# Convolution input of the first block: ten of twelve weight units as seven half-size products

### Which function is being tuned?

```python
def modulated_residual(x, c, g, w_mod, b_mod, fn):
    shift, scale, gate = ada_params(c, w_mod, b_mod)
    h = rms_norm(x, g) * (1 + scale) + shift
    return x + gate * fn(h)

def short_conv_mixer(h, w_in, conv_w, w_out):      # h: (1, 256, 1024), w_in: (1024, 3072)
    b_gate, c_gate, u = jnp.split(h @ w_in, 3, axis=-1)
    v = c_gate * u
    conv = lax.conv_general_dilated(               # causal, width 3, one filter a channel
        v, conv_w.astype(v.dtype)[:, None, :], window_strides=(1,),
        padding=[(CONV_WIDTH - 1, 0)], dimension_numbers=('NWC', 'WIO', 'NWC'),
        feature_group_count=v.shape[-1])
    return (b_gate * conv) @ w_out
```

### What was edited?

The weight tiles are reordered (`CONV_ORDER`): the first eight pairs hold the two factors of one channel tile each, the last four pairs the gates. Units 0 and 11 stay as 16 matmuls of 128x256. Units 1 to 10 go through `Seven`: 28 matmuls of 128x128, with four 128x512 sums of weight quarters, four sums of token quarters once, and five 128x128 additions a unit on VectorE; ScalarE copies one product a unit and the upper left quarter. VectorE multiplies and convolves the tile of unit u-1 at the start of its turn for unit u, and multiplies by the gates two tiles a unit as these come; the last two gates are read in PSUM. The gated result stays in `tmp`, and the out projection reads it there. The last operation of the stage on VectorE is the gate of output 23, and two modulation units follow that output on TensorE. `Seven` gets two hooks for where its quarters are written; the other stages keep their places.

```diff
--- before.py
+++ after.py
@@ -723,14 +723,33 @@
                     dve.tensor_tensor(k.X[:, i - 1, LAT], k.X[:, i - 1, LAT], Y[:, i - 1, 0:S], ALU.add).then_inc(out_ready.sem, 1)
 
 
+CONV_ORDER = [o for i in range(8) for o in (16 + i, 8 + i)] + list(range(8))
+
+
 def stage_conv_in(k, ada, pre):
 
+
     nc = k.nc
-    n_out = 24
+    n_out, h, units = 24, S // 2, 12
     Z = k.W[:, 0:n_out * S].rearrange("p (o t) -> p o t", o=n_out)
     tmp = k.W[:, n_out * S:n_out * S + 8 * S].rearrange("p (o t) -> p o t", o=8)
-    p = Plan([i // KD for i in range(n_out * KD)], ada.units)
+    p = Plan([i // KD for i in range(n_out * KD)], ada.units, seven=units - 1)
     unit_done, out_done, signals, total = p.unit_done, p.out_done, p.signals, p.total
+    done = {("C21", 0): 8, ("C12", 0): 8, ("first", 0): 2}
+    for n, name in enumerate(("S1", "S3", "S2", "S4")):
+        done[name, 1] = n + 1
+    for n, name in enumerate(("T1", "T3", "T2", "T4")):
+        done[name, 0] = n + 5
+    n = 8
+    for u in range(1, units - 1):
+        for name, v in [("U2", u), ("U3", u), ("C22", u)] + \
+                [(x, u + 1) for x in ("S1", "S3", "S2", "S4")] * (u + 2 < units) + [("C21", u), ("C12", u)]:
+            n += 1
+            done[name, v] = n
+        done["x1", u], done["first", u] = 2 * u + 1, 2 * u + 2
+    seven = Seven(k, p, k.H[:, :, LAT], S, (n_out + 8) * S, done)
+    seven.top = lambda u: Z[:, CONV_ORDER[2 * u], h:S]
+    seven.bottom = lambda u: Z[:, CONV_ORDER[2 * u + 1], :]
     with nc.Block() as block:
         @block.sync
         def _(sp):
@@ -743,43 +762,79 @@
         @block.tensor
         def _(pe):
             pre.tensor(pe)
-
-            def before(o):
-                if o >= 4:
-                    pe.wait_ge(k.act.sem, k.act.at(o - 3))
-            gemm(k, pe, n_out, KD, lambda kk: k.H[:, kk, LAT], lambda o: k.ps[:, o % 4, 0:S], before, signals,
+            gemm(k, pe, 2, KD, lambda kk: k.H[:, kk, LAT], lambda o: k.ps[:, o, 0:S], lambda o: None, signals,
                  plan=p, ada=ada, ready=pre.ready)
+
+            def first_free(u):
+                pe.wait_ge(k.act.sem, k.act.at(done["first", u - 1]))
+
+            def sums_done(u):
+                pe.wait_ge(k.dve.sem, k.dve.at(done["S4", u] if u > 1 else done["T4", 0]))
+            for u in range(1, units - 1):
+                seven.products(pe, u, first_free, sums_done)
+                for place, v in p.beside(u):
+                    ada.unit(pe, place, v)
+            gemm(k, pe, 2, KD, lambda kk: k.H[:, kk, LAT], lambda o: k.ps[:, 4 + o, 0:S], lambda o: None, signals,
+                 first=(n_out - 2) * KD, plan=p, ada=ada)
 
         @block.scalar
         def _(act):
             pre.scalar(act)
-            for o in range(n_out):
+            for o in range(2):
                 act.wait_ge(k.mm.sem, k.mm.at(out_done[o]))
-                act.activation(Z[:, o, :], k.ps[:, o % 4, 0:S], ACT.Copy).then_inc(k.act.sem, 1)
+                act.activation(Z[:, CONV_ORDER[o], :], k.ps[:, o, 0:S], ACT.Copy).then_inc(k.act.sem, 1)
+            for u in range(1, units - 1):
+                seven.copy_first(act, u)
+                seven.product_done(act, u, seven.P2)
+                act.activation(Z[:, CONV_ORDER[2 * u], 0:h], seven.bank(seven.FIRST), ACT.Copy).then_inc(k.act.sem, 1)
 
         @block.vector
         def _(dve):
             pre.vector(dve)
+            seven.sums(dve, 1)
+            for kk in range(KD):
+                pre.ready(dve, kk)
+            seven.tokens(dve)
             link = Link(k.dvel, dve)
-            for i in range(8):
-                dve.wait_ge(k.act.sem, k.act.at(17 + i))
+
+            def outputs(u):
+                dve.wait_ge(k.act.sem, k.act.at(done["first", u]))
+                dve.wait_ge(k.dve.sem, k.dve.at(done["C12", u]))
+
+            def convolve(i):
+                outputs(i)
                 v, y = Z[:, 16 + i, :], tmp[:, i, :]
                 w = lambda j: k.v("conv_w", j * 8 + i)
                 link(dve.tensor_tensor(v, v, Z[:, 8 + i, :], ALU.mult))
                 link(dve.tensor_scalar(y, v, w(2), None, ALU.mult))
                 link(dve.scalar_tensor_tensor(y[:, 1:S], v[:, 0:S - 1], w(1), y[:, 1:S], ALU.mult, ALU.add))
                 link(dve.scalar_tensor_tensor(y[:, 2:S], v[:, 0:S - 2], w(0), y[:, 2:S], ALU.mult, ALU.add))
-            dve.wait_ge(k.mm.sem, k.mm.at(out_done[n_out - 1]))
-            for i in range(8):
-                link.mark(dve.tensor_tensor(k.H[:, i, LAT], tmp[:, i, :], Z[:, i, :], ALU.mult))
+
+            def gated(u):
+                outputs(u)
+                for i in (2 * u - 16, 2 * u - 15):
+                    link.mark(dve.tensor_tensor(tmp[:, i, :], tmp[:, i, :], Z[:, i, :], ALU.mult))
+
+            for u in range(1, units - 1):
+                convolve(u - 1) if u <= 8 else gated(u - 1)
+                seven.early(dve, u)
+                if u + 2 < units:
+                    seven.sums(dve, u + 1)
+                seven.late(dve, u)
+            gated(units - 2)
+            for o in range(2):
+                dve.wait_ge(k.mm.sem, k.mm.at(out_done[n_out - 2 + o]))
+                link.mark(dve.tensor_tensor(tmp[:, 6 + o, :], tmp[:, 6 + o, :], k.ps[:, 4 + o, 0:S], ALU.mult))
             link.close()
     k.mm.base += total
-    k.act.base += n_out
+    k.act.base += done["first", units - 2]
+    k.dve.base += n
     k.dma.base += 32
     k.unit += len(p.order)
-
-
-def stage_out_residual(k, gate, rms, finish=None):
+    return tmp
+
+
+def stage_out_residual(k, x, gate, rms, finish=None):
 
     nc = k.nc
     unit_done, out_done, signals, total = plan([i // KD for i in range(8 * KD)])
@@ -795,7 +850,7 @@
                     finish.tensor(pe)
                 if o >= 4:
                     pe.wait_ge(k.dve.sem, k.dve.at(o - 3))
-            gemm(k, pe, 8, KD, lambda kk: k.H[:, kk, LAT], lambda o: k.ps[:, o % 4, 0:S], before, signals)
+            gemm(k, pe, 8, KD, lambda kk: x[:, kk, :], lambda o: k.ps[:, o % 4, 0:S], before, signals)
 
         @block.vector
         def _(dve):
@@ -847,6 +902,8 @@
         self.S = [take(4 * WIDE).rearrange("p (s n) -> p s n", s=4) for _ in range(2)]
         self.x1, self.u2, self.u3, self.c12 = ([take(h), take(h)] for _ in range(4))
         self.up = [take(n), take(n)]
+        self.top = lambda u: self.c12[u % 2]
+        self.bottom = lambda u: self.up[u % 2]
 
     def quarter(self, u):
         w = self.k.ring[:, self.k.slot(self.plan.at(u)), :]
@@ -924,15 +981,15 @@
         dve.tensor_tensor(self.u3[u % 2], self.bank(self.SEVENTH), self.u2[u % 2], ALU.add).then_inc(k.dve.sem, 1)
         dve.wait_ge(k.dve.sem, k.dve.at(done["U3", u]))
         self.product_done(dve, u, self.P5)
-        dve.tensor_tensor(self.up[u % 2][:, h:2 * h], self.bank(self.FIFTH), self.u3[u % 2], ALU.add).then_inc(k.dve.sem, 1)
+        dve.tensor_tensor(self.bottom(u)[:, h:2 * h], self.bank(self.FIFTH), self.u3[u % 2], ALU.add).then_inc(k.dve.sem, 1)
 
     def late(self, dve, u):
 
         k, h = self.k, self.h
         self.product_done(dve, u, self.P4)
-        dve.tensor_tensor(self.up[u % 2][:, 0:h], self.bank(self.SEVENTH), self.u2[u % 2], ALU.add).then_inc(k.dve.sem, 1)
+        dve.tensor_tensor(self.bottom(u)[:, 0:h], self.bank(self.SEVENTH), self.u2[u % 2], ALU.add).then_inc(k.dve.sem, 1)
         self.product_done(dve, u, self.P3)
-        dve.tensor_tensor(self.c12[u % 2], self.bank(self.FIFTH), self.u2[u % 2], ALU.add).then_inc(k.dve.sem, 1)
+        dve.tensor_tensor(self.top(u), self.bank(self.FIFTH), self.u2[u % 2], ALU.add).then_inc(k.dve.sem, 1)
 
 
 def stage_swiglu(k, i, ada, pre, rms, finishes):
@@ -3521,17 +3578,17 @@
     rms = beside(10240)
     stage_start(k, first, rms)
     finish_alone(k, finish1(k, first, 0, k.W[:, 0:WIDE]))
-    stage_conv_in(k, second, norm1(k, 0, rms))
+    x = stage_conv_in(k, second, norm1(k, 0, rms))
     finish = finish1(k, second, 1, k.W[:, 0:WIDE], late=0)
     rms = beside(10240)
-    stage_out_residual(k, gate(0), rms, finish)
+    stage_out_residual(k, x, gate(0), rms, finish)
     pre, rms = norm1(k, 1, rms), beside(6144)
     rows = k.W[:, 15360:15360 + WIDE]
     stage_swiglu(k, 1, Several(third, fourth, fifth), pre, rms,
                  [finish1(k, third, 2, rows), finish1(k, fourth, 3, rows), finish2(k, fifth, 0, rows)])
     stage_attention(k, norm1(k, 2, rms))
     rms = beside(10240)
-    stage_out_residual(k, gate(2), rms)
+    stage_out_residual(k, k.H[:, :, LAT], gate(2), rms)
     moe = Moe(k)
     stage_router(k, moe, norm1(k, 3, rms))
     unit0 = stage_experts(k, moe, gate(3))
@@ -3613,7 +3670,7 @@
     q, kx, v = np.split(i["attn_w_qkv"][0], 3, axis=1)
     pad64 = lambda w: np.pad(w, ((0, 0), (0, 64)))
     first = wide_units(i["mod_w"][0, 0])
-    parts = [first[0:8], woven(units(tiles(i["conv_w_in"][0])), wide_units(i["mod_w"][0, 1]), first[8:12]), units(tiles(i["conv_w_out"][0])),
```

(1 more changed line is left out.)

### What does the profiler show before the change?

The page is one execution under the profiler, slowest core; times in us unless marked ns, Lnnn a source line. Parts: engine busy times, 40 slices in busy tenths (PEclk is TensorE's granted clock), DMA queues, the critical chain, the costliest instruction groups (busy, mean ns, idle before and its releaser), DMA issues. The chain is left out here.

```text
span 3434.3 us, 54420 instructions
## 1 busy us (share of the span) xinstructions
PE 3189.5 (93%) x24210; PEld 1926.6 (56%) x24210; DVE 995.1 (29%) x2185; ACT 593.8 (17%) x1336; POOL 225.3 (7%) x198
## 2 busy tenths in 40 slices
PE   7999996899999999989988999999898888888998
PEld 4788784633323332254765544444544777777887
DVE  0255115311100110023064233420313555461560
ACT  1010012210000000032144200000202343432100
POOL 0000000000000000000032100000000223131000
PEclk9999998899999999979989899999798989998999
DMA  9778841169988889922002133333211000004340
GB/s 365 280 281 326 326 176 65 56 265 377 377 352 344 341 360 376 390 77 74 2 1 98 49 123 146 119 127 121 80 50 58 14 21 17 14 3 180 120 155 13
DMA packets 88492, 577.04 MB, mean 168 GB/s; under 512 B 9536, under 2 KB 15936, under 8 KB 20672
## 3 DMA queue, kind: packets, MB, share of 16 engines
q1 hardware_dynamic: 84800, 568.27, 42.4%
q10 hardware_dynamic: 3456, 5.24, 0.4%
HBM read 567.19 MB, written 6.29 MB: 167 GB/s over the span
## 5 line engine op out<-in xcount | busy, mean ns | idle before, releaser
L267 PE MATMUL ps<-H,ring 128*128 128x256 f32 (+1 forms) x2928 | 909.4, 473 | 19.3 <-ACT H L557 8.9
L267 PEld LDWEIGHTS ps<-H,ring 128*128 128x128 f32 x2928 | 567.4, 195 | 361.1 <-issue 309.5
L267 PE MATMUL ps<-W,ring 128*128 128x256 f32 (+1 forms) x1488 | 470.3, 477 | 11.3 <-DVE W L2858 8.0
L1706 PE MATMUL ps<-ring,W 128*32 128x512 f32 (+1 forms) x2816 | 474.1, 596 | 1.7 <-ACT H L1766 1.7
L267 PEld LDWEIGHTS ps<-W,ring 128*128 128x128 f32 x1488 | 284.6, 193 | 199.2 <-issue 172.3
L1706 PEld LDWEIGHTS ps<-ring,W 128*32 128x32 f32 (+1 forms) x2816 | 136.6, 123 | 288.1 <-issue 285.5
L1730 PE MATMUL ps<-ring,W 128*64 128x512 f32 (+1 forms) x1408 | 240.1, 598 | 0.0
L1988 DVE SCALAR_TENSOR_TENSOR W<-ps,vec,W 128x189 f32<-128x189 f32 (+3 forms) x396 | 173.3, 438 | 14.0
L1730 PEld LDWEIGHTS ps<-ring,W 128*64 128x64 f32 (+1 forms) x1408 | 65.0, 123 | 169.3 <-issue 169.3
L3383 POOL TENSOR_TENSOR ring<-ring 128x512 f32<-128x512 f32 x96 | 124.5, 1315 | 529.7 <-DVE ring L3407 461.8
L1814 DVE TENSOR_TENSOR H<-ps,H 128x256 f32<-128x256 f32 x66 | 28.0, 424 | 358.0 <-ACT H L1757 358.0
(11 more groups left out here) (427 smaller groups left out, 3130.0 us busy)
## 6 DMA issues: line engine op xcount, KB each, us to landing
ring<-weights SPq DMA_DIRECT2D x528, 1024.0 KB, 7.1
rkv<-W ACTq DMA_DIRECT2D x16, 256.0 KB, 2.0
ring<-rkv SPq DMA_DIRECT2D x8, 512.0 KB, 3.7
X<-tokens SPq DMA_DIRECT2D x2, 1024.0 KB, 8.6
ring<-rw_tiles SPq DMA_DIRECT2D x8, 256.0 KB, 2.7
rkv<-W ACTq DMA_DIRECT2D x8, 128.0 KB, 2.1
ring<-rkv SPq DMA_DIRECT2D x8, 128.0 KB, 3.7
out<-X SPq DMA_DIRECT2D x8, 128.0 KB, 1.9
```

The source lines that it names most:

```text
L267: mm = pe.matmul(out(o), lhsT=k.ring[:, k.slot(at), p * P:(p + 1) * P], rhs=rhs(kk), start=kk == 0, stop=kk == kt - 1)
L1706: mm = pe.matmul(ps[at:at + n, r, :], lhsT=moe.Hg[:, kt, FIRST * e + first:FIRST * e + first + n], rhs=w[e][:, kk * WIDE:(kk + 1) * WIDE], ...
```

### How fast was the old version?

| | |
|---|---|
| time, median of 3 | 3435.51 us (3429.36 to 3435.82) |
| profiled execution, its own time | 3436.1 us |
| span in the trace | 3434.3 us |
| TensorE busy (matmul) | 3189.5 us, 93% |
| VectorE / ScalarE / GpSimd busy | 995.1 / 593.8 / 225.3 us |
| 39.7 to 142.5 us, matmuls of the convolution input: TensorE / VectorE busy | 102.21 / 15.53 us |
| the same stretch: granted clock, DMA share, rate | 0.97, 0.86, 340 GB/s |
| 190 to 250 us, the seven-product stage: TensorE / VectorE busy | 60.00 / 29.29 us |
| the same stretch: granted clock, DMA share, rate | 1.00, 0.83, 322 GB/s |
| 145.6 to 152.0 us / 152.0 to 158.0 us: granted clock | 0.55 / 1.00 |
| VectorE, mean of one: sum of weight quarters 128x512 / product added up 128x128 | 685 / 292 ns |
| VectorE, mean of one: the four operations of the convolution of a tile | 426, 353, 484, 482 ns |

### Faster or slower?

The kernel needs nearly the same time, 0.33% less.

| | before | after |
|---|---|---|
| median time | 3431.94 us (8 runs, 3428.33 to 3435.82) | 3420.82 us (8 runs, 3417.13 to 3425.66) |
| profiled execution / span | 3436.1 / 3434.3 us | 3419.28 / 3417.5 us |
| TensorE busy, VectorE busy | 3189.5, 995.1 us | 3173.7, 1036.4 us |

The ratio is 0.9967, 95% interval 0.9956 to 0.9978: 11 us faster, between 7.5 and 15 us. The forecast was 3422.7 us (3418 to 3428.5), counted from the three-run median of 3435.51 us; over eight runs the kernel before has 3431.94 us.

What follows compares the result with a forecast made beforehand. The prediction took TensorE to bound the convolution input (busy 102.21 of 102.8 us). Shorter units, pause and clock summed to 6.6 + 3.2 + 3.0 = 12.8 us off 3435.5, giving 3422.7 us, range 3418 to 3428.5.

Steps and rivals of the forecast that it cites:

- Shorter units: Convolution input: a unit with a modulation pair takes 8.30 us as seven products instead of 8.96; ten units save 6.6 us.
- The pause: End of the convolution input: TensorE's 3.65 us standstill shrinks to 0.4 us left for the change of stage, saving 3.2 us.
- The clock: Start of the out projection: 3.0 us come back if a 0.4 us pause leaves the clock alone; later stages shift whole.
- VectorE: forecast no wait: Convolution input: a VectorE turn takes 5.9 us against about 6.4 or 8.3 of TensorE; P4's sum is ready over 1 us ahead.
- The strongest way to a slower kernel: Convolution ahead of VectorE's sums puts 1.75 us on TensorE's path in eight turns, clock still falls: 3439.7 us; slower 0.02.
- Transfers: Convolution input: transfers need some 10% more rate, about 370 GB/s at most, below the peaks of the stage.

### Why the forecast held, and which of its terms did not

**Main cause.** The kernel is 11 us faster (ratio 0.9967, 0.9956 to 0.9978) because TensorE, which was busy without a gap in the convolution input, got less work there and a shorter pause behind it. Nine of the ten seven-product units took 0.66 us less each, 5.9 us, and the pause ahead of the out projection fell from 3.65 to 0.87 us, 2.8 us. The clock that no longer falls in that pause made the start of the out projection 2.85 us shorter, of which 1.4 us were left at the RWKV mixer. With the order and gates of the change but plain products, the way through convolution and out projection was 5.6 us shorter and the median 1.7 us less (0 to 6.2); with seven products but the last convolution and the gate products left to the end, it was 9.2 us shorter and the median 5.0 us less (3.1 to 9.3); with both, 11.5 us and 11 us (7.5 to 15).

**Shorter units: forecast 6.6 us, measured 5.9.** The price of a unit was right to 0.01 us, as the stage that already ran seven products gave it: 8.30 us a unit and modulation pair. The count was wrong. The first seven-product unit needs PSUM bank 0, which the unit ahead of it still held until ScalarE had copied it, and that wait of 0.56 us ate most of its gain. With other banks for the two outputs ahead, the wait was gone and the end of the out projection came 0.67 us earlier.

**The pause: forecast 3.2 us, measured 2.8.** Leaving 0.4 us for the change of stage was a guess. With TensorE itself the last engine, 0.87 us passed between its last matmul and the first of the next stage.

**The clock: forecast 3.0 us, and this is the step that failed.** Locally it was right. The granted clock no longer falls to 0.50 ahead of the out projection, and its first 16 records take 3.69 us instead of 6.54, 2.85 us less. The forecast then let all later stages shift as a whole. They did not: the same code from the next norm to the last norm ahead of the RWKV mixer took 2274.06 us before and 2275.52 after, so 1.5 of the 2.85 us were gone again. With the old kernel and TensorE merely kept busy through the pause, only this term was left: 2.86 us shorter to the end of the out projection, 2.78 us longer after it, net 0.1 us, and a time that did not fall (ratio 0.9998 to 1.0017). Two kernels had the full fall of the clock, and their later stages agreed (2274.06 and 2273.97 us); six had it in part or not at all, and took 2275.5 to 2277.0. The granted clock accounts for the difference: over those stages it stood at half for 210.5 us in each of the two, and for 213.9 us after the change (214.4 to 217.8 us in the five others). About half of the loss after the change is visible in the next norm, which ran at a clock of 1.00 before and mostly 0.50 after: 12.30 us became 13.04. The Trainium skill, "TensorE: Matmul & The Clock Gate", section "What's actually happening", calls the monitor's window "free-running", so that the moment of a change of clock depends on where the matmuls land in it. The traces agree with that reading: the clock held through a pause of 3.16 us in one kernel and fell about 2.1 us into a pause in another, and in the first unit, whose matmuls were the same in all eight traces, it rose at moments from 43.0 to 46.0 us. So the loss in the later stages is one of the clock; that it follows from the avoided fall, and not from the moment at which each profiled execution met the changes of the clock, rests on two executions against six and on the median of the kernel with the filled pause, and is not shown beyond that.

**The sum.** 5.9 + 2.8 + 2.85 - 1.5 = 10.1 us at the RWKV mixer, against 12.8 forecast and 11 measured in the time (7.5 to 15). The forecast time of 3422.7 us came within 2 us of the measured 3420.8 partly by luck: it took a gain 1.7 us too large off a time 3.6 us too high, as the three runs it started from had a median of 3435.5 us, and eight have 3431.9. The RWKV mixer's scan stages cannot settle the last microsecond: from that norm to the next one behind the scan (2454.25 to 3176.45 us before), eight executions of identical code took 713.0 to 722.5 us. Of the 16.8 us by which the spans of the profiled pair differ, 6.3 lie in that stretch (722.2 us before, 715.9 after), so the two spans alone would have overstated the change.

**VectorE: forecast no wait, measured none.** The strongest way to a slower kernel was the convolution ahead of the sums in VectorE's order. From the first seven-product unit to the out projection TensorE's only waits were those for the copy and for the change of stage. The margins are thin, though. The forecast had the sum that the sixth product waits for ready over 1 us ahead; the least was 0.82 us. It did not look at the last weight sum, which was ready 0.20 us ahead of its product in the tenth unit and 0.48 us ahead in the two other units that follow one without modulation. That leaves next to no room for a further operation of VectorE ahead of those sums, which takes 0.29 us even at 128x128.

**Transfers: forecast no limit, measured none.** The DMA share of the stage rose from 0.86 to 0.91 and TensorE never waited for a transfer in it. The rate went above the 370 GB/s that the forecast called the most: 407 GB/s at a share of 1.00 from 104 to 120 us.

### What carries over to other kernels?

Take the price of a unit from a stage that already runs it, and the number of units from the buffers: the first unit of a new kind also waits for what its predecessor left in PSUM. Move the work that only the end of a stage holds (gates, last copies) under matmuls, and count the pause at its full length. Count a clock that no longer falls as a local gain only: while the next pause can make it fall again, expect less than the whole of it in the end (here 1.4 us of 2.85 were left after the change, and 0.1 of 2.86 with the pause filled). Compare the later stages, whose code is the same, over several executions before you read a difference of a microsecond or two.

### What did the runs show of the hardware?

- The granted clock fell in pauses of 3.23, 3.65 and 3.70 us and held through one of 3.16 us, with TensorE busy without a gap ahead of each. It fell 2.1, 2.6 and 3.5 us after TensorE had stopped, so no single length of pause decides it, and half clock then lasted into the work for different times: the first 16 records took 6.48, 6.54 and 5.27 us. Each is one execution.
- In the six traces where the clock fell less ahead of the out projection, later stages whose code was the same had 3.4 to 7.3 us more at half clock and took 1.5 to 2.9 us longer over 2274 us.
- Seven products of half size are seven eighths of the arithmetic, yet a unit fell only from about 7.0 to 6.35 us (two units and a modulation pair took 14.56 us, the pair 1.85). In the stretch of the products weight loads were in progress all of the time (67.72 to 76.65 us: weight load busy 8.93 of 8.93 us, each 128x128 load at 192 ns), where a plain unit had them for 6.0 of its 7.1 us. That loading weights is what kept the unit above seven eighths is a guess that no run tested.
